# A hybrid encoder block on eight cores: Hyena group in two chunks of 512 channels, with a reordered weight stream and 17 weight slots

**Trace summary.** How to read it: one execution, slowest core, us unless ns; L and a number is a source line. 1 busy time by engine, 2 the same in 40 slices (tenths; PEclk the granted TensorE clock), 3 DMA queues, 4 the chain that set the end, 5 groups by cost and what they waited for, 6 DMA issues and landing times.

```text
span 876.4 us, 6892 instructions; the slowest of 8 cores (865.4 to 876.4 us)
## 1 busy us (share of the span) xinstructions
PE 677.0 (77%) x2944; PEld 290.0 (33%) x2944; DVE 219.4 (25%) x276; ACT 96.8 (11%) x151; POOL 55.1 (6%) x53
## 2 busy tenths in 40 slices
PE   6899998999899988799766666666666666565665
PEld 4677332877433334463221111111111111111111
DVE  2477762778761011200010000000000000000001
ACT  2212312011304101010010010000000000000010
POOL 0623201040200000010000000000000000000000
PEclk9999999999999999999999999999999999999998
DMA  8997899967799999999999999999999999999991
GB/s 224 332 334 220 249 353 326 344 228 256 237 296 338 339 346 341 333 331 338 343 343 344 341 345 335 345 340 343 338 341 342 345 331 343 342 343 326 343 343 71
DMA packets 40279, 277.17 MB, mean 316 GB/s; under 512 B 5015, under 2 KB 5048, under 8 KB 7736
## 3 DMA queue, kind: packets, MB, share of 16 engines
q1 hardware_dynamic: 38576, 269.34, 91.5%
q0 software_dynamic: 1584, 7.34, 2.7%
q10 hardware_dynamic: 88, 0.04, 0.0%
HBM read 276.44 MB, written 0.26 MB: 316 GB/s over the span
## 4 chain that ended last, share of the span: by engine, by line
DMA 59%; PE 30%; DVE 7%; SPq 2%; issue 1%; ACT 1%; DVEq 0%
DMA slot<-weights 57%; PE ps L506 7%; PE ps L458 7%; PE ps L469 4%; PE ps L587 3%; DMA xg_all<-x_all_t 2%; PE ps L552 2%; PE ps L853 2%; PE ps L813 2%; DVE xg_win L1321 1%; PE ps L540 1%; PE ps L625 1%; PE ps L642 1%; DVE tap_product L1301 1%; PE ps L547 0%
## 5 line engine op out<-in xcount | busy, mean ns | idle before, releaser
L469 PE MATMUL ps<-slot,xf_t 128*64 128x512 f32 x704 | 171.9, 610 | 98.6 <-DMA slot<-weights 97.7
L506 PE MATMUL ps<-xg_all,slot 128*128 128x256 f32 x512 | 118.6, 391 | 7.3 <-DMA slot<-weights 3.8
L458 PE MATMUL ps<-slot,h_ff 128*64 128x512 f32 x352 | 85.2, 604 | 48.5 <-DMA slot<-weights 45.8
L469 PEld LDWEIGHTS ps<-slot,xf_t 128*64 128x64 f32 x704 | 44.0, 137 | 219.2 <-DMA slot<-weights 148.5
L506 PEld LDWEIGHTS ps<-xg_all,slot 128*128 128x128 f32 x512 | 99.7, 196 | 27.6 <-issue 8.9
L458 PEld LDWEIGHTS ps<-slot,h_ff 128*64 128x64 f32 x352 | 22.3, 136 | 110.8 <-DMA slot<-weights 65.9
L1500 DVE TENSOR_TENSOR ffn_product<-ps,par 128x384 f32<-128x384 f32 x11 | 6.1, 557 | 188.4 <-PE ps L901 188.4
L1511 DVE TENSOR_TENSOR h_ff<-ps,gate_silu 128x128 f32<-128x128 f32 x11 | 3.2, 293 | 182.3 <-ACT gate_silu L1133 182.3
L1127 ACT ACTIVATE gate_val<-ps,rstd_masked 128x512 f32<-128x512 f32 x11 | 7.6, 687 | 365.8 <-PE ps L469 365.8
L458 PE MATMUL ps<-slot,o_t 128*64 128x512 f32 x128 | 31.8, 630 | 11.4 <-DMA slot<-weights 11.3
L458 PE MATMUL ps<-slot,q_t 128*64 128x512 f32 x128 | 29.6, 599 | 6.0 <-DMA slot<-weights 4.4
(11 more groups left out here) (193 smaller groups left out, 538.9 us busy)
## 6 DMA issues: line engine op xcount, KB each, us to landing
slot<-weights SPq DMA_DIRECT2D x251, 1024.0 KB, 33.1
mem_sb<-mem_n POOLq DMA_DIRECT2D x1, 2048.0 KB, 15.0
xg_all<-x_all_t SPq DMA_DIRECT2D x3, 512.0 KB, 13.0
w_filt_sb<-w_filt POOLq DMA_DIRECT2D x6, 256.0 KB, 8.9
slot<-weights SPq DMA_DIRECT2D x2, 512.0 KB, 8.2
decay_sb<-decay SPq DMA_DIRECT2D x1, 1024.0 KB, 17.6
skip_sb<-skip POOLq DMA_DIRECT2D x4, 256.0 KB, 7.8
decay_sb<-decay POOLq DMA_DIRECT2D x1, 1024.0 KB, 6.7
```

Of the source, the lines that this page charges most:

```text
L458: mm = pe.matmul(ps[rows(g), banks + b, :], stationary, w[:, c:c + HALF], start=start, stop=stop)
L469: mm = pe.matmul(ps[rows(g), bank, :], stationaries(k, g), w[:, c:c + HALF], start=start and k == 0, stop=stop and k == 1)
L506: mm = pe.matmul(ps[:, bank + t // 2, (t % 2) * S:(t % 2 + 1) * S], w[:, c:c + P], xg_all[:, 4 * q + k, :], start=(q == 0 and k == 0 and t ...
```

**Old kernel.**

- time, median of 3 runs: 892.96 us (878.19 to 895.42)
- profiled execution: its time / span of its slowest core: 878.19 us / 876.4 us
- spans of the eight cores: 865.4 to 876.4 us
- PE / DVE / ACT / POOL busy: 677.0 / 219.4 / 96.8 / 55.1 us
- moved by DMA: 277.17 MB, mean 316 GB/s
- chain that ended last: DMA 59%, PE 30%, DVE 7%

**Reference program.**

```python
h = RMSNorm(x); p = h @ W_in          # columns: GLU value | GLU gate | Hyena v, x1, x2, each 1024 wide
# Conformer: a * sigmoid(gate) -> depthwise conv (31) -> LayerNorm over channels -> swish
# Hyena:     short conv (3) on v, x1, x2, then
z = x2 * (h2 * (x1 * (h1 * v)))       # h1, h2: convolutions over all 256 tokens, by FFT, with a skip term
# h1, h2 come from features -> sin-MLP -> filter columns -> decay -> division by their norm
x += concat(conformer, hyena) @ W_out
x += CrossAttention(RMSNorm(x), RMSNorm(mem))      # 4 heads, w_q, w_k, w_v, w_o, all 2048 x 2048
x += ConvGLU_FFN(RMSNorm(x))                       # 2048 -> 2 * 5632 -> conv (3), gate -> 2048
out = RMSNorm(x)
```

**Patch.** The two orders of the Hyena group are run for one half of the channels after the other: v and x1 of channels 0 to 511 (proj0, proj1), then v and x1 of channels 512 to 1023 (proj2, proj3). The chain transform, multiply, back, gate with x1, transform, multiply, own tokens back is complete for the first chunk before the second chunk's first multiplication. The pieces of GLU stand between those of proj1, those of x2 among those of proj2. The window's tokens are no longer scaled by their reciprocal norm ahead of GLU and x2; the results are scaled instead, by a value per token. The tiles `turned`, `v_tok`, `x1_tok` and `own_tok` are single instead of double, each filter has a spectrum of its own, and `squares` has four buffers. There are ten slots at first; seven join, the earliest where the decay table lies, and two of them (DECAY, CONFORMER) serve only pieces before W_q. The memory tokens are loaded in two halves on the weights' queue, at the seventh piece of W_q, into these two slots. The SBUF addresses of nearly all tiles change.

```diff
+CHUNKS = 2
+PROJECTIONS = 4
+FILTERS = 4
+CONVS = 4
+PROJ_COLS = (0, 2, 1, 3)
+PROJ_BANK = (0, 2, 2, 2)
...
+def piece_stream():
+    order = [("proj0", q) for q in range(4)]
+    for q in range(4):
+        order += [("proj1", q)] + [("glu", 4 * q + n) for n in range(4)]
+    order += [("proj2", 0), ("x2", 0), ("x2", 1), ("proj2", 1), ("x2", 2), ("x2", 3), ("proj2", 2), ("proj2", 3)]
+    order += [("x2", n) for n in range(4, 8)]
+    order += [("proj3", q) for q in range(4)]
+    for kind in ("out", "q", "k", "v", "o"):
+        order += [(kind, n) for n in range(16)]
+    return order
...
-SLOTS_AT = (0, 8, 16, 24, 32, 40, 48, 56, 69, 103, 111, 77, 135, 85, 143, 93)
-FIRST_SLOTS = 9
-SPECTRUM0, SPECTRUM1, TOKENS0, FIRST_HALF, TOKENS1, SECOND_HALF, WINDOW = range(FIRST_SLOTS, len(SLOTS_AT))
-JOINING = {OUT0 + 5: (SPECTRUM0, SPECTRUM1), OUT0 + 8: (WINDOW,), OUT0 + 10: (TOKENS0, FIRST_HALF), OUT0 + 14: (TOKENS1,), Q0 + 3: (SECOND_HALF,)}
+STREAM = piece_stream() + FFN_ORDER
+PIECES = len(STREAM)
+PIECE_AT = {name: i for i, name in enumerate(STREAM)}
+OUT0, Q0, K0, V0, O0 = (PIECE_AT[kind, 0] for kind in ("out", "q", "k", "v", "o"))
+FFN0 = PIECE_AT[FFN_ORDER[0]]
+SLOTS_AT = tuple(5 + 8 * n for n in range(10)) + (85, 93, 101, 109, 117, 149, 157)
+FIRST_SLOTS = 10
+TOKENS0, TOKENS1, SPECTRUM0, SPECTRUM1, SPECTRUM2, DECAY, CONFORMER = range(FIRST_SLOTS, len(SLOTS_AT))
+JOIN_AT = {TOKENS0: PIECE_AT["proj3", 1], TOKENS1: PIECE_AT["proj3", 3], SPECTRUM0: PIECE_AT["proj2", 1],
+           SPECTRUM1: PIECE_AT["proj2", 3], SPECTRUM2: PIECE_AT["proj3", 2], DECAY: PIECE_AT["proj1", 3],
+           CONFORMER: PIECE_AT["proj3", 1]}
+MEM_AT = Q0 + 6
 def slot_plan():
-    plan, free, last, uses = [], list(range(FIRST_SLOTS)), {}, {}
+    plan, held, uses = [], {}, {}
+    free_at = {slot: JOIN_AT.get(slot, slot - FIRST_SLOTS) for slot in range(len(SLOTS_AT))}
     for i in range(PIECES):
-        free = list(JOINING.get(i, ())) + free
-        slot = free.pop(0)
-        plan.append((slot, uses.get(slot, 0), last.get(slot)))
-        uses[slot], last[slot] = uses.get(slot, 0) + 1, i
-        if slot != WINDOW:
-            free.append(slot)
-    return plan
-PLAN = slot_plan()
+        usable = [slot for slot in free_at if slot not in (DECAY, CONFORMER) or i < Q0]
+        slot = min(usable, key=lambda n: (free_at[n], n))
+        plan.append((slot, uses.get(slot, 0), held.get(slot)))
+        uses[slot], held[slot], free_at[slot] = uses.get(slot, 0) + 1, i, i
+    return plan, held
+PLAN, HELD = slot_plan()
...
-                elif slot in (SPECTRUM0, SPECTRUM1):
+                elif slot == TOKENS0:
+                    sp.wait_ge(piece_used, PIECE_AT["proj3", 1] + 1)
+                elif slot == TOKENS1:
+                    sp.wait_ge(piece_used, PIECE_AT["proj3", 3] + 1)
+                elif slot == SPECTRUM0:
+                    sp.wait_ge(multiplied, 1)
+                elif slot == SPECTRUM1:
                     sp.wait_ge(multiplied, 2)
-                elif slot == WINDOW:
-                    sp.wait_ge(turn_full, 3)
-                elif slot == TOKENS0:
-                    sp.wait_ge(piece_used, proj_piece(3, 1) + 1)
-                elif slot == FIRST_HALF:
-                    sp.wait_ge(dft_full, 3)
-                elif slot == TOKENS1:
-                    sp.wait_ge(piece_used, proj_piece(3, 3) + 1)
-                elif slot == SECOND_HALF:
-                    sp.wait_ge(dft_full, 4)
+                elif slot == SPECTRUM2:
+                    sp.wait_ge(multiplied, 3)
+                elif slot == DECAY:
+                    sp.wait_ge(taps_windowed, FILTERS)
+                elif slot == CONFORMER:
+                    sp.wait_ge(conf_done, 8)
+                    sp.wait_ge(x2_done, 1)
...
+            def load_memory(t):
+                sp.wait_ge(piece_used, HELD[(DECAY, CONFORMER)[t]] + 1)
+                sp.dma_start(mem_sb[:, t, :], mem_n[:, t, :]).then_inc(mem_landed[t], 16)
             sp.dma_start(xg_all[:, 0:2, :], x_all_t[:, 0:2, :]).then_inc(first_tokens_landed, 16)
-            gains = slice(COL["g_mix"], PARAM_COLS)
-            sp.dma_start(par[:, gains], params[:, gains]).then_inc(gains_landed, 16)
             sp.dma_start(slots[0][:, 0:PIECE // 2], weights[0][:, 0:PIECE // 2]).then_inc(first_piece_landed, 16)
             sp.dma_start(xg_all[:, 2:4, :], x_all_t[:, 2:4, :]).then_inc(x_landed[0], 16)
             sp.dma_start(slots[0][:, PIECE // 2:PIECE], weights[0][:, PIECE // 2:PIECE]).then_inc(landed[0], 16)
-            sp.dma_start(w_inner_sb[:, 0:2, :], w_inner.rearrange("l k n -> k l n")).then_inc(inner_landed, 16)
-            sp.dma_start(w_inner_sb[:, 2, :], w_inner[1]).then_inc(inner_landed, 16)
             load_tokens(1)
             load_piece(1)
-            load_w_filt(sp, 0)
-            sp.dma_start(xg_win[:, :, :], x_win_t).then_inc(x_win_landed, 16)
             load_tokens(2)
             load_piece(2)
+            load_tokens(3)
+            sp.dma_start(xg_win[:, :, :], x_win_t).then_inc(x_win_landed, 16)
+            load_w_filt(sp, 0)
+            load_piece(3)
             load_decay(sp, 0)
-            load_tokens(3)
             sp.dma_start(dft_sb[:, :, :], dft).then_inc(dft_landed, 16)
             sp.dma_start(par[:, 0:COL["g_mix"]], params[:, 0:COL["g_mix"]]).then_inc(params_landed, 16)
-            for i in range(3, PIECES):
+            for i in range(4, PIECES):
+                if i == MEM_AT:
+                    load_memory(0)
+                    load_memory(1)
                 load_piece(i)
...
-            pool.wait_ge(piece_used, OUT0 + 9)
+            for c in range(CONVS - 1):
+                fold_back(c)
+            pool.wait_ge(x2_done, 1)
             pool.dma_start(xs[:, :], x_own).then_inc(own_landed, 16)
-            pool.wait_ge(last_folded, 1)
-            pool.dma_start(mem_sb[:, :, :], mem_n).then_inc(mem_landed, 16)
...
             mlp_layer(0)
             project(0, 0)
             mlp_layer(1)
...
             mlp_layer(2)
             project(0, 2)
             filter_taps(0)
+            statistics()
             project(0, 3)
-            statistics()
             filter_spectrum(0)
             project(1, 0)
             filter_energy(0)
+            turn(0)
+            glu_piece(0)
+            glu_piece(1)
+            filter_taps(1)
+            glu_piece(2)
+            glu_piece(3)
             project(1, 1)
-            filter_taps(1)
+            filter_spectrum(1)
+            glu_piece(4)
+            glu_piece(5)
+            filter_energy(1)
+            glu_piece(6)
+            glu_piece(7)
+            filter_taps(2)
             project(1, 2)
-            filter_spectrum(1)
+            filter_spectrum(2)
+            glu_piece(8)
+            glu_piece(9)
+            filter_energy(2)
+            glu_piece(10)
+            glu_piece(11)
+            filter_taps(3)
             project(1, 3)
-            filter_energy(1)
-            turn(0)
-            for q in range(16):
+            filter_spectrum(3)
+            for q in range(12, 16):
                 glu_piece(q)
-                if q == 1:
-                    filter_taps(2)
-                elif q == 5:
-                    filter_spectrum(2)
-                elif q == 9:
-                    filter_energy(2)
-                    turn(1)
-                elif q == 13:
-                    filter_taps(3)
-            for q in range(8):
-                x2_piece(q)
-                if q == 2:
-                    filter_spectrum(3)
-                elif q == 6:
-                    filter_energy(3)
+            filter_energy(3)
+            transform(0)
             pe.wait_ge(glu_done, 1)
-            turn_half(u_tok, 5, u_turned)
+            turn_half(u_tok, 1, u_turned)
             project(2, 0)
-            pe.wait_ge(k_root_done, FILTERS)
+            turn(1)
+            x2_piece(0)
+            x2_piece(1)
+            project(2, 1)
+            transform_back(0)
+            x2_piece(2)
+            x2_piece(3)
+            transform(1)
+            project(2, 2)
+            project(2, 3)
+            x2_piece(4)
+            x2_piece(5)
+            transform_own(0, 1)
+            x2_piece(6)
+            x2_piece(7)
+            turn_own(0, 1)
+            channel_sum(0)
+            turn(2)
+            project(3, 0)
+            channel_sum(1)
             pe.wait_ge(x2_tok_copied, 1)
-            turn_half(x2_tok, 4, x2_turned)
-            project(2, 1)
-            transform(0)
-            project(2, 2)
-            transform(1)
-            project(2, 3)
-            transform_back(0)
-            project(3, 0)
+            turn_half(x2_tok, 0, x2_turned)
+            transform(2)
+            project(3, 1)
+            project(3, 2)
             transform_back(1)
-            turn(2)
-            project(3, 1)
-            transform(2)
-            project(3, 2, 0, 2)
-            channel_sum(0)
-            project(3, 2, 2, 4)
```

(130 more changed lines are left out.)

439 lines of the change are left out of this document (190 added, 249 removed).

**Estimate beforehand.** Bound by its weight stream behind about 263 us; before that, at most 37 us recoverable: the first 14 fully, the later 23 partly. The stream ending 6 us ahead took the profiled 878 us to 872, range 855 to 890.

**Effect.** The changed kernel is slower: 904.04 us, median of 13 runs, against 877.47 us of the kernel before (14 runs on the same chip). The forecast was 872 us, no change.

What follows compares the result with a forecast made beforehand.

Steps and rivals of the forecast that it cites:

- the weight stream 6 us ahead: Weight stream from about 267 us to the end: expected 267 - 261 = 6 us ahead, give or take 6.
- The kernel is bound by its weight stream behind 263 us: Behind about 263 us the weight stream moves 338 to 345 GB/s, and little can be gained there.
- The first 14 us of lost stream: Fourth and fifth slices, losing 7.9 and 6.0 us: should come back, as short GLU pieces between projection pieces turn slots evenly.
- TensorE's own work up to the end of the x1 projections: Before W_out: this work hardly changes, so W_out still starts near 225 to 230 us.
- The serial chain of the second chunk: From the last projection to W_out's eight closing pieces: keeps the 34 us it took before (231.71 to 265.54).
- The memory load at the head of the weights' queue: Its second half waits for W_out's thirteenth piece until about 260 us, with only 62 pieces loaded.
- The strongest way to the other side: Faster by over 2%, chance 0.24: short wait for memory slots, 20 to 25 us come back, about 855 us.
- slower by over 2%: Outcome for the whole kernel's time, given a chance of 0.14, with no mechanism named.

**Why the prediction was wrong.**

The prediction said 872 us, no change, with the weight stream 6 us ahead; measured were 904.04 us, and a ratio of 1.0205 (1.0155 to 1.0254).

The main cause: two kinds of small loads stand at the wrong place in an in-order queue, and the new order made them matter. POOL issues the next filter's columns behind its sums of squares; TensorE now wants the fourth filter's columns 10 us earlier than before the change (112.8 against 122.8 us on core 1) and waits 5.2 us for them, and all that follows up to the closing pieces of W_out, its last four, comes 5 to 10 us late. And the second half of the memory tokens stands in the weights' queue and waits 23.0 us for one piece of W_out to be used; no weight load is issued meanwhile, and once those already issued have landed the DMA engines stand at 0 GB/s for 6 us and near it for some more. With the filter loads issued ahead of the sums the ratio to the kernel before was 1.0059 (1.0025 to 1.0092) instead of 1.0205; with the memory loads on another queue as well it was 0.9921 (0.9885 to 0.9957). The memory loads moved alone took 11.1 us off the time (904.13 to 893.07 us, both with a low clock on most cores).

Point by point:

- The kernel is bound by its weight stream behind 263 us, and what counts is how far the stream is by then. Right: behind 307 us both kernels moved 340 GB/s.
- The first 14 us of lost stream (66 to 110 us) come back. Right in place: on core 3, in the stretch 66 to 110 us, the rate went from 224 and 248 GB/s to 323 and 311. But the next 65 us, which had run at 341 GB/s, fell to 285. With the filter columns' and the table's loads ahead of the sums it was 312, so about half of the fall comes with TensorE's wait, in which no slot is freed; the other half stayed, and no run isolates it. The prediction took every stretch that was full before as full afterwards.
- TensorE's own work up to the end of the x1 projections hardly changes, so W_out starts at 225 to 230 us. This is the step that failed. The work hardly changed; the start moved to 237.7 us on core 3 and 242.6 on core 1. The sum had put a price on engines' work and on slots, and none on side loads, though the kernel before already issued the last filter columns behind the sums, at 108.0 us. With only the filter loads ahead of the sums W_out started at 226 to 233 us, near the forecast.
- The serial chain of the second chunk keeps its 34 us. Right: 32.6 us on core 3.
- The memory load at the head of the weights' queue holds the stream at about 62 pieces until the thirteenth piece of W_out is used, about 260 us. Right in mechanism, wrong in its end: the chain ended at 270 to 276 us and the load went out at 273 to 278 (the undisturbed cores), as that end hangs on the failed step. And the hold was priced too low even so: with the filter loads ahead of the sums, and W_out back near its forecast start, the load still went out only at 260 to 270 us, and the kernel was 0.6% slower than the one before instead of 0.7% faster, some 11 us short of the forecast. Moving the memory loads too gave about 12 (ratio 1.0059 to 0.9921). A part of that is the later end; the rest was not traced. The late end here and the hole at 110 to 175 us turned the 6 us ahead into 16 us behind by 307 us.
- The strongest way to the other side was given as faster, if that chain ends near 245 us. It never did, in any run. With the filter loads and the memory loads both moved it ended at 260 to 267 us, the stream was 8.4 us ahead by 307 us (core 1), and the kernel 0.8% faster: about the gain that was forecast, which the kernel as it was given did not have. The way that came nearest to what was measured, slower by over 2%, had 0.14.

The loads also took longer. The decay table took 6.6 us to land before and 16.7 us after (core 1; 6.6 to 7.7 and 16.4 to 17.5 us on the eight cores), though it is the same 1 MB from the same queue. While it was under way the DMA engines' share was 0.81 before (83 to 90 us) and 1.02 after (79 to 96 us): with the weights' queue better fed, the load beside it took longer. The Trainium skill, "DMA: Bandwidth & Descriptors", section "Queues, rings and completion order", has each DMA engine take turns between the queues that have work for it, a packet at a time; the trace agrees in so far as the one load grew 2.5-fold when the other queue kept the engines busy throughout.

What stays open: part of the 1.0205 is the granted clock. At full clock the change costs 1.4% (887.51 us, one execution, against 875.6 us); the rest goes with cores that were granted 0.81, and what sets that off was not found (last section).

**What to carry to other kernels.**

When a change moves work on the busiest engine earlier, list every small load that this work needs, on whichever queue, with the time at which it is issued and what stands ahead of it in that queue; and expect each to land later once the main stream is fuller, as the decay table did (6.6 to 16.7 us). Issue a load as soon as its buffer is free, not behind the arithmetic of the engine that happens to issue it. Never let a transfer with a long wait stand in the queue that feeds everything: its wait costs the whole stream from the moment at which the queued transfers run out.

**What the runs showed of the hardware.**

The clock of 0.81. In one execution of the changed kernel, on a second chip, all eight cores went through much the same (this is core 1):

```profile
112.00:116.00 4.00, 0.00 (x0) 0.00 (x0) 3.79 (x3) 0.00 (x0) 0.00 (x0) 0.96 1.01 267
116.00:120.00 4.00, 2.35 (x6) 1.19 (x8) 0.14 (x1) 0.00 (x0) 0.57 (x1) 0.50 1.02 403
120.00:124.00 4.00, 4.00 (x14) 2.27 (x11) 2.43 (x3) 0.00 (x0) 0.00 (x0) 0.69 0.99 265
124.00:128.00 4.00, 4.00 (x20) 3.54 (x19) 2.29 (x2) 1.68 (x1) 0.00 (x0) 1.00 0.70 296
128.00:132.00 4.00, 4.00 (x12) 2.24 (x11) 1.23 (x1) 1.68 (x4) 3.60 (x3) 0.82 0.20 66
132.00:140.00 8.00, 8.00 (x29) 2.41 (x29) 5.60 (x10) 2.94 (x4) 0.44 (x2) 0.81 0.93 329
```

TensorE waits for the filter columns; the clock falls to 0.50, which is 1.2 GHz, is back at 1.00 (2.4 GHz) from 124 to 128 us, and then stays at 0.81, neither of its two levels, to about 288 us, though TensorE was busy without a gap from 175 to 263 us. The Trainium skill, "TensorE: Matmul & The Clock Gate", section "Seeing it yourself", tells of a peak-current limiter that holds a whole die at 13/16 of the clock under dense matmuls. The 0.81 agrees with 13/16; that it takes a whole die does not: in the profiled execution of the changed kernel cores 6 and 7 had 0.81 from 154 to 286 us and cores 4 and 5 had 1.00 up to 264. And the kernel before, in its profiled execution, had 1.00 on all eight cores from 140 to 219 us, with TensorE busy for 43.5 to 44.0 of the last 44 us.

Does the wait set it off? It comes right before the fall on that chip: all 5 executions of the changed kernel there took over 903 us, while 6 of 7 of the kernel before, which does not wait for filter columns, took 871 to 873. But on another chip 6 of 7 executions of that same kernel before had cores at the low clock (899.8 to 923.7 us). And on a third chip 7 of 10 took under 883 us with the columns' and the table's loads ahead of the sums, but only 3 of 10 with the columns' alone, though the longest wait for columns in the profiled execution was 1.5 us there. So the wait is at most one trigger of several, and this was not settled.

A stream can end raggedly. In the first profiled execution with the filter loads and the memory loads both moved, core 1's DMA engines had a share of 0.61, 0.20, 0.06 and 0.01 in the four stretches of 4 us from 848 to 864 us, and TensorE waited until 861.3 us for the last weight; before the change the share was 1.01 and 0.98 up to 856 us, then 0.44 and 0.04, and the last weight came at 862.9. So a stream that had been some 3.5 MB ahead by 307 us was 1.6 us ahead at its end. In the second such execution, on another chip, core 1's tail was short (0.15 and 0.00 from 848 to 856 us), and TensorE began with the last weight piece at 852.4 us. What makes the tail long or short was not found.
